# Pooling sums on GpSimd, value loads on the synchronizing engine's queue, and new gates loaded once and turned

## The diff under test

The new rows' gates are loaded in one request, as they lie, and turned by TensorE into their place in place of eight element-wise turning loads and a negation. SP requests the values, the first two right behind the first keys. The running sums are made by GpSimd behind the masks of groups 1 to 6; VectorE keeps the mixing, behind groups 2, 3, 6 and 7. The prompt's scan of gates goes from group 1 to group 8, and the products go to groups 5 to 7 and 9 to 11. The next group's bias is requested behind the values.

```diff
-        turns = [("lc", 0, 0), ("lc", 0, 1)]
+        turns = [("lc", 0, 0), ("lc", 0, 1), ("new", 0, 0)]
...
+        PRODUCTS = {5: (0, 1), 6: (2, 3), 7: (4,), 9: (5, 6), 10: (7, 8), 11: (9,)}
+        STEPS = ((1, 0), (2, 1), (4, 2), (8, 3))
+        ADDS = {1: (0, 0), 2: (0, 1), 3: (1, 0), 4: (1, 1), 5: (1, 2), 6: (1, 3)}
+        MIXES = {2: (0, 0), 3: (0, 1), 6: (1, 2), 7: (1, 3)}
...
-            for b in range(STREAMS):
-                sp.dma_start(nls[HEADS * b:HEADS * (b + 1), PAST:KEYS],
-                             t["logf_s"][NEW * b:NEW * (b + 1), :].rearrange("n h -> h n"),
-                             allow_slow_non_contiguous=True).then_inc(S["f_in"], 16)
+            sp.dma_start(ls[:], t["logf_s"].rearrange("(b n) h -> n b h", n=NEW)).then_inc(S["f_in"], 16)
...
             load_keys(0)
             load_keys(1)
+            load_values(0)
+            load_values(1)
...
+            load_bias(0)
             for g in range(GROUPS):
-                load_bias(g)
                 if g + 2 < GROUPS:
                     load_keys(g + 2)
+                if g >= 2:
+                    load_values(g)
+                if g + 1 < GROUPS:
+                    load_bias(g + 1)
...
-            pool.wait_ge(S["u_in"], 16)
-            load_values(0)
-            load_values(1)
             pool.wait_ge(S["mask_in"], 16 * (HG - 1))
-            add_mask(0)
-            add_mask(1)
-            for g in range(2, GROUPS):
-                load_values(g)
+            def add(n, half, i):
+                step = STEPS[i][0]
+                src, srcs = (sums[:, (i - 1) % 2, :], sumss[:, (i - 1) % 2, :, :]) if i else (z[:, half, :], zs[:, half, :, :])
+                lo = 2 * step - 1
+                dst, dsts = sums[:, i % 2, :], sumss[:, i % 2, :, :]
...
+                if n >= 2:
+                    pool.wait_ge(S["mixed_ready"], min(n - 1, 2))
...
+                pool.tensor_tensor(dst[:, lo:L], src[:, lo:L], src[:, lo - step:L - step], ALU.add).then_inc(S["summed"], 1)
+                pool.tensor_tensor(dsts[:, :, lo:SL], srcs[:, :, lo:SL], srcs[:, :, lo - step:SL - step], ALU.add
+                                   ).then_inc(S["summed"], 1)
+
+            for g in range(GROUPS):
                 add_mask(g)
+                if g in ADDS:
+                    add([*ADDS].index(g), *ADDS[g])
...
-            def level(half, i):
+            def mixing(half, i):
+                step, g = STEPS[i]
+                dve.wait_ge(S["summed"], 2 * ([*ADDS.values()].index((half, i)) + 1))
...
-                link(dve.tensor_tensor(dst[:, lo:L], src[:, lo:L], src[:, lo - step:L - step], ALU.add))
-                link(dve.tensor_tensor(dsts[:, :, lo:SL], srcs[:, :, lo:SL], srcs[:, :, lo - step:SL - step], ALU.add))
...
-                if g == FIRST_LEVEL - 1:
+                if g in MIXES:
+                    mixing(*MIXES[g])
+                if g == 8:
                     dve.tensor_tensor_scan(nf[:], nl[:], zero[0:HEADS, :], 0.0, ALU.add, ALU.add).then_inc(S["nf_ready"], 1)
-                if FIRST_LEVEL <= g < FIRST_LEVEL + len(LEVELS):
-                    level(*LEVELS[g - FIRST_LEVEL])
```

More of the change, by code:

```diff
@@ L1286, in pool_and_streams @@
         lc = sb("o_lc", [P, STREAMS, CT, HEADS])
+        ls = sb("o_ls", [NEW, STREAMS, HEADS])
         nl = sb("o_nl", [HEADS, SEQ])
@@ L1301, in pool_and_streams @@
                  "u_in hist_in w_in lf_in lc_in lc_ready f_in zeroed ready turned taken_dve taken_act chain mixed_ready "
-                 "product y_ready nf_ready nf_stored").split()
+                 "product summed y_ready nf_ready nf_stored").split()
         S = {n: sems("s_" + n) for n in names}
         k_in, v_in, bias_in = ([S[f"{n}_in{i}"] for i in range(2)] for n in ("k", "v", "bias"))
-        turns = [("lc", 0, 0), ("lc", 0, 1)]
+        turns = [("lc", 0, 0), ("lc", 0, 1), ("new", 0, 0)]
         turns += [("u", half, g) for g in range(QT // 4) for half in range(2)]
@@ L1322, in turn_out_of @@
                 return zs[:, half, :, 0:HIST], bank[:, 0:STREAMS * HIST].rearrange("p (b n) -> p b n", n=HIST)
+            if kind == "new":
+                return nls[:, PAST:KEYS], bank[0:STREAMS * HEADS, 0:NEW]
             if kind == "lf":
@@ L1328, in turn_sign @@
         def turn_sign(n):
-            return -1.0 if turns[n][0] in ("lf", "lc") else 1.0
+            return -1.0 if turns[n][0] in ("lf", "lc", "new") else 1.0
         CHUNKS_Y = [(half, 512 * i, min(512 * i + 512, ROWS)) for half in range(2) for i in range(5)]
[L1334 to L1342, removed]
-            for b in range(STREAMS):
-                body(b)
+        PRODUCTS = {5: (0, 1), 6: (2, 3), 7: (4,), 9: (5, 6), 10: (7, 8), 11: (9,)}
+        STEPS = ((1, 0), (2, 1), (4, 2), (8, 3))
+        ADDS = {1: (0, 0), 2: (0, 1), 3: (1, 0), 4: (1, 1), 5: (1, 2), 6: (1, 3)}
+        MIXES = {2: (0, 0), 3: (0, 1), 6: (1, 2), 7: (1, 3)}
         block = ctx.enter_context(nc.Block())
@@ L1374, in load_bias, with load_values @@
                                  t["nF_s"][row:row + 1, :].broadcast_to([NEW, KEYS])).then_inc(bias_in[s], 16)
+            def load_values(g):
+                b, s = divmod(g, 2)
+                cols = slice(s * QKV_W, (s + 1) * QKV_W)
+                wait_past(sp, S["valued"], g - 1)
+                src = t["cache_v"][0, b:b + 1, :, s * HG:(s + 1) * HG, :]
+                sp.dma_start(v_rows[:, s], src.rearrange("o (n p) h d -> p (o n) (h d)", p=P)).then_inc(v_in[s], 16)
+                sp.dma_start(v_new[:, s], t["v_s"][b * NEW:(b + 1) * NEW, cols]).then_inc(v_in[s], 16)
             load_keys(0)
             load_keys(1)
+            load_values(0)
+            load_values(1)
             sp.wait_ge(S["consts"], 2)
@@ L1422, in _ @@
                 pool.memset(count[:, :, i:i + 1], float(i + 1)).then_inc(S["ready"], 1)
[L1424 to L1430, removed]
             def add_mask(g):
@@ L1436, in add_mask @@
                                    ).then_inc(S["bias_ready"], 1)
-            pool.wait_ge(S["u_in"], 16)
-            load_values(0)
-            load_values(1)
             pool.wait_ge(S["mask_in"], 16 * (HG - 1))
-            add_mask(0)
-            add_mask(1)
-            for g in range(2, GROUPS):
-                load_values(g)
+            def add(n, half, i):
[3 more added lines that the diff above has]
+                dst, dsts = sums[:, i % 2, :], sumss[:, i % 2, :, :]
+                if n == 0:
+                    pool.wait_ge(S["taken_dve"], (len(turns) + 1) // 2)
+                    pool.wait_ge(S["taken_act"], len(turns) // 2)
+                else:
+                    pool.wait_ge(S["summed"], 2 * n)
+                if n >= 2:
+                    pool.wait_ge(S["mixed_ready"], min(n - 1, 2))
+                if n == 5:
+                    pool.wait_ge(S["mixed_ready"], 2)
+                pool.tensor_tensor(dst[:, lo:L], src[:, lo:L], src[:, lo - step:L - step], ALU.add).then_inc(S["summed"], 1)
+                pool.tensor_tensor(dsts[:, :, lo:SL], srcs[:, :, lo:SL], srcs[:, :, lo - step:SL - step], ALU.add
+                                   ).then_inc(S["summed"], 1)
+            for g in range(GROUPS):
                 add_mask(g)
+                if g in ADDS:
+                    add([*ADDS].index(g), *ADDS[g])
         @block.scalar
@@ L1474, in pooled @@
             def pooled(g):
-                for n in products_of(g):
+                for n in PRODUCTS.get(g, ()):
                     half, a, b = CHUNKS_Y[n]
@@ L1513, in take @@
                 dve.tensor_scalar(dst, src, turn_sign(n), None, ALU.mult).then_inc(S["taken_dve"], 1)
-            def level(half, i):
-                step, g = ((1, 0), (2, 1), (4, 2), (8, 3))[i]
-                src, srcs = (sums[:, (i - 1) % 2, :], sumss[:, (i - 1) % 2, :, :]) if i else (z[:, half, :], zs[:, half, :, :])
-                lo = 2 * step - 1
+            def mixing(half, i):
+                step, g = STEPS[i]
+                dve.wait_ge(S["summed"], 2 * ([*ADDS.values()].index((half, i)) + 1))
@@ new lines, in mixing @@
+                part = slice(GD * (g % 2), GD * (g % 2) + GD)
+                inv_w = 1.0 / (2 * step)
+                out = z[part, half, HIST:]
+                link(dve.scalar_tensor_tensor(out[:, HIST:SEQ], dst[part, 2 * HIST:L], inv_w,
+                                              out[:, HIST:SEQ], ALU.mult, ALU.subtract))
+                link(dve.tensor_tensor(first[part, :], dst[part, HIST:2 * HIST], count[part, half, :], ALU.mult))
+                link(dve.tensor_tensor(out[:, 0:HIST], first[part, :], out[:, 0:HIST], ALU.subtract))
@@ L1539, in keys @@
+                last = dve.scalar_tensor_tensor(mixs[part, half, :].rearrange("p (b n) -> p b n", n=NEW),
+                                                dsts[part, :, HIST:], inv_w, zs[part, half, :, HIST:],
+                                                ALU.mult, ALU.subtract)
+                last.then_inc(S["mixed_ready"], 1)
```

(29 more changed lines are left out.)

## The computation

```python
# pooling: trailing means over 2, 4, 8, 16 rows, 64 channels each, minus the row itself
for g, w in enumerate(POOL_WINDOWS):
    win_sum = cs[:, end:end + T, sl] - cs[:, end - w:end - w + T, sl]
    count = jnp.minimum(pos + 1.0, float(w))[None, :, None]
    outs.append(win_sum / count - uf[..., sl])
y = jnp.einsum('btgc,gcd->btgd', mixed, w_pool).reshape(B, T, POOL_WIDTH) * pool_scale
...
# streams: forgetting attention over cached and new rows, 12 heads of 64
F_all = jnp.cumsum(jnp.concatenate([past_logf, logf], axis=1), axis=1)
s = q k^T * HEAD_DIM**-0.5 + F_all[query] - F_all[key]      # masked to k_pos <= q_pos
att = softmax(s) v
```

## Where the time went without the edit

| | before |
|---|---|
| time, median of 3 runs | 3363.95 us (3362.82 to 3366.81) |
| profiled execution, its own time | 3356.65 us |
| its span | 3355.2 us |
| PE (TensorE) busy | 3088.6 us (92%) |
| DVE (VectorE) busy | 2069.8 us (62%) |
| ACT (ScalarE) busy | 1537.5 us (46%) |
| POOL (GpSimd) busy | 262.6 us (8%) |
| granted TensorE clock, mean | 0.964 |

### One profiled run, no edit

One profiled execution on the slowest core, in us unless ns is written; L12 is line 12 of the kernel. 1 busy time (PEld: TensorE's weight loads), 2 busy tenths in 40 slices (PEclk: granted clock), 3 DMA queues, 4 the chain that ended last, 5 costly groups with the idle time before them and its releaser, 6 DMA issues. The chain is left out here.

```text
span 3355.2 us, 48244 instructions
## 1 busy us (share of the span) xinstructions
PE 3088.6 (92%) x17260; PEld 2660.6 (79%) x17260; DVE 2069.8 (62%) x3477; ACT 1537.5 (46%) x2618; POOL 262.6 (8%) x274
## 2 busy tenths in 40 slices
PE   4999999468599999998797999999999999999997
PEld 2899999345388888886686999899899888888886
DVE  3656765364298989897465555655655655565554
ACT  2444443223388888886222443444444333333331
POOL 0000000111011212121000000100100100020001
PEclk7999999689799999999998999999999999999999
DMA  5768676679543434331877434533533532353231
GB/s 197 255 240 288 237 252 218 195 240 290 161 123 90 119 88 121 86 85 54 238 220 221 154 125 131 194 125 125 200 125 125 207 99 89 100 200 101 89 99 50
DMA packets 375270, 533.09 MB, mean 159 GB/s; under 512 B 27784, under 2 KB 307856, under 8 KB 368189
## 3 DMA queue, kind: packets, MB, share of 16 engines
q1 hardware_dynamic: 361105, 470.66, 44.9%
q0 software_dynamic: 14016, 60.50, 5.2%
HBM read 410.69 MB, written 107.95 MB: 155 GB/s over the span
## 5 line engine op out<-in xcount | busy, mean ns | idle before, releaser
L2350 PE MATMUL c_psu<-c_hT,c_up_hi 128*128 128x384 f32 (+1 forms) x2560 | 707.0, 357 | 18.3 <-ACTq L2244 18.1
L2295 DVE TENSOR_TENSOR c_ff<-c_ff,c_psd 128x512 f32<-128x512 f32 x544 | 369.7, 686 | 246.7 <-PE c_psd L2363 244.3
L2350 PEld LDWEIGHTS c_psu<-c_hT,c_up_hi 128*128 128x128 f32 x2560 | 471.4, 188 | 62.7 <-issue 19.4
L2350 PE MATMUL c_psu<-c_hT,c_up_lo 128*128 128x384 f32 (+1 forms) x1280 | 456.8, 357 | 0.0
L2236 ACT ACTIVATE c_relu<-c_psu 128x384 f32<-128x384 f32 (+1 forms) x160 | 85.3, 533 | 801.0 <-PE c_psu L2350 801.0
L2363 PE MATMUL c_psd<-c_dn_hi,c_a_hi 128*128 128x512 f32 x1088 | 424.1, 390 | 4.5 <-DVE c_ff L2295 4.5
L2363 PE MATMUL c_psd<-c_dn_hi,c_a_lo 128*128 128x512 f32 x1088 | 424.9, 391 | 0.0
L2363 PE MATMUL c_psd<-c_dn_lo,c_a_hi 128*128 128x512 f32 x1088 | 424.6, 390 | 0.0
L693 PE MATMUL p_psm<-p_whi,p_hT_hi 128*128 128x384 f32 (+1 forms) x952 | 321.6, 338 | 6.4 <-DVE p_split L613 6.4
L693 PE MATMUL p_psm<-p_whi,p_hT_lo 128*128 128x384 f32 (+1 forms) x952 | 315.0, 331 | 0.0
L693 PE MATMUL p_psm<-p_wlo,p_hT_hi 128*128 128x384 f32 (+1 forms) x952 | 310.9, 327 | 0.0
(11 more groups left out here) (247 smaller groups left out, 5342.1 us busy)
## 6 DMA issues: line engine op xcount, KB each, us to landing
c_up_raw<-in_w_up_dram SPq DMA_DIRECT2D x80, 1024.0 KB
c_dn_raw<-in_w_down_dram SPq DMA_DIRECT2D x80, 1024.0 KB
p_raw<-in_w_in_dram SPq DMA_DIRECT2D x24, 1536.0 KB, 7.7
s_krows<-in_cache_k_dram SPq DMA_DIRECT2D x16, 1536.0 KB, 8.2
s_vrows<-in_cache_v_dram POOLq DMA_DIRECT2D x16, 1536.0 KB, 10.2
p_wm<-in_w_mod_dram POOLq DMA_DIRECT2D x16, 1024.0 KB, 5.9
q_split<-p_split SPq DMA_DIRECT2D x34, 384.0 KB, 2.8
k_split<-p_split SPq DMA_DIRECT2D x34, 384.0 KB, 3.1
```

The source lines that it names most:

```text
L2295: dve.tensor_tensor(out, out, ps_d[bank_of(u, p, wide)][:], ALU.add).then_inc(dn_free, 1)
L2350: done = pe.matmul(ps_u[g][:, 0:rows], w[p][:, k, f], x[:, k, 0:rows], start=begin, stop=end)
```

## Timing with the edit

New time over old: 0.9919, so faster.

| | before | after |
|---|---|---|
| time, median | 3363.99 us | 3338.61 us (3334.99 to 3340.27) |
| ratio to before, 95% interval | | 0.9919 (0.9905 to 0.9932) |
| span of the profiled execution | 3355.2 us | 3335.6 us |
| joined stage, first request to last turned output | 256.61 us | 232.05 us |

The kernel became faster by 25.4 us by the medians and by 27 us by the ratio (0.0081 x 3364). The stage is counted from its first request, at 599.25 us before and 602.91 us after, to TensorE's last turned output, at 855.86 and 834.96 us. Its 24.6 us are nearly the whole gain of the medians. The spans of the two profiled executions differ by only 19.6 us, since stages that nothing touched differ by some us between any two executions: all that lies outside this stage took 5.0 us longer in the second (the stage itself began 3.7 us later).

A forecast was written before the change was run, and what follows sets the result against it. TensorE was taken to set the joined stage's pace, except in six of sixteen groups where VectorE's sums hold it up; 16.3 us for sums plus 3 us for the start less 2 us, net 17 us: 3347 us, range 3338 to 3358 us.

The forecast's parts named there:

- Six sums at 2.71 us, 16.3 us: Joined stage, six groups: taking both running-sum additions off VectorE saves 6 x 2.71 = 16.3 us, all inside TensorE's idle time.
- the forecast took 11 us or more for a group: Joined stage: each sum is made at least a group of 11 us or more ahead of its mixing, so VectorE should not wait.
- I give back 2 us: Joined stage: 2 us lost because fast groups come nearer to full DMA engines and GpSimd's additions may hold up VectorE's operations.
- The fear of GpSimd: Joined stage: GpSimd's additions may hold up VectorE's operations; counted within the 2 us given back.
- The products only change groups: Joined stage: the moved products only change groups; no gain or loss was counted for them.
- I count 3 us: Ahead of the groups: one gate load replaces eight holding the queue 4.67 us; requests about 4 us sooner, 3 us counted.
- The values' requests, priced only as a risk: Joined stage: keys, values and next bias share one queue, the bias behind 3 MB (9.4 us); 22 us could come back.
- The way to the other side: Joined stage: fifteen groups each wait 1.5 us for their bias, 22 us come back, ending at 3369 us; slower: 0.07.
- That GpSimd's sum takes 6 to 7 us: Joined stage: GpSimd needed 3.1 us for 1,024 columns, so 6 to 7 us was estimated for a sum of 2,062.
- The scan costs nearly what it cost: Joined stage: the scan of the prompt's gates moves to a later group and costs there what it cost before.

## Afterwards

### Why the prediction was right in direction and too small

The prediction named VectorE's running sums as what holds TensorE up in six groups of the joined stage, forecast 17 us (3347 us, range 3338 to 3358 us), and the kernel gained 25.4 us by the medians, 27 us by the ratio, which puts the time at 3336.7 us against the median before, just under the range.

**Main cause, right.** The gain comes from taking the running sums off VectorE. With the sums alone put back there, the stage took 251.31 us and not 232.05 us, 19.3 us more (17.3 us of it in the six groups), and the kernel's ratio to before went from 0.9919 to 0.9978, 0.59% or 20 us. That is some three quarters of the whole gain. In a mixing group (one in which VectorE also mixes a finished sum with the rows) TensorE waited 5.28 us for VectorE's copy of the keys before the change and 2.19 us after it.

**Where it failed: the sizes in the sum.** It gave back 2 us where 0.9 us were lost, and it put at nothing both what TensorE's work gains when its pauses go and what the moved products (TensorE's multiplications by the pooling weights) give. The forecast was 16.3 us for the running sums and 3 us for the start, less 2 us; in the stage 24.6 us came. The six groups gained 16.4 us while they took in five of the ten products; the groups that gave these products up gained 3.7 us, for which the forecast had nothing; the start gave 3.3 us up to the scores of group 1; the scan of the prompt's gates, moved from group 1 to group 8, lost 0.5 us; group 14 and the end of the stage gave 1.7 us that was not forecast.

- *Six sums at 2.71 us, 16.3 us, "all inside TensorE's idle time".* The idle time was right: TensorE's fell from 33.5 to 17.8 us in the six groups, 15.8 us. What it left out is that TensorE's work itself gets faster when its pauses go. Its busy time in these groups fell by 0.6 us with five products more in them, at a granted clock of 0.91 and not 0.82. One group with a sum, no mixing and no product in either kernel went from 13.68 to 10.06 us, 3.62 us for 2.71 us of work taken away: 2.00 us less idle and 1.62 us less busy for the same work, with the granted clock up from 0.88 to 1.00 (1.00 is 2.4 GHz, the higher of its two levels; a mean below it is a stretch partly at 1.2 GHz). In the first mixing group, where a pause stays, it was 16.78 to 14.07 us, 2.71 us. Also, the forecast took 11 us or more for a group; a plain one takes 10.06 us.
- *"I give back 2 us"* for full DMA engines and for GpSimd holding up VectorE. Of it came only the 0.9 us of late biases told below. The DMA share reached 0.96 in the freed group, and its interval was the 10.06 us of a plain group all the same; the four mixings took 2.26 to 2.27 us, as before. The fear of GpSimd names a real mechanism, which this order of requests avoids: GpSimd's sum begins when the bias lands and is done before the mixing starts. In one group the room was only 0.3 us, so it was luck as well: the forecast did not count it. With the values' requests put back on GpSimd ahead of mask and sum, the two met, the mixing took 2.83 to 3.52 us in three groups and the kernel 3346.78 us; with the requests on GpSimd but behind the sum, mixing took 2.27 us and the kernel 3338.21 us.
- *"The products only change groups", at no gain.* The five intervals that had held all ten products fell from 58.4 to 54.7 us with five of them. Where the others went, two in group 6, a mixing group, cost nothing: its interval was 13.37 us, no longer than the 14.07 and 14.01 us of mixing groups without one. Those in groups 5 and 7 did cost: with all products back in their old groups these two were 1.9 and 1.2 us shorter, the five old intervals 58.4 us again, and in group 6 sum and mixing met, 3.7 us more. The stage was then 7.6 us longer; the time, 0.9935 against 0.9919, is too near to show it. So the products hardly cost less by themselves; they also keep the sum clear of the mixing, which the forecast did not count.
- *"I count 3 us"* for the start of the groups: the first copy of keys came 3.74 us sooner, and the scores of group 1 3.3 us sooner. Most is the one gate load: with the values requested by GpSimd again but the one load kept, the groups started 35.83 us after the stage's first request, with eight loads as well 38.88 us, and 35.04 us in the changed kernel. This term was right.
- *The values' requests, priced only as a risk.* Before, GpSimd masked the last group's bias behind its request for values, 0.87 us after the last scores began; after, 1.5 us ahead of them. Group 14 and the end got 1.7 us shorter. That the requests alone did this was not tried by itself.

**The way to the other side came to under 1 us.** The prediction feared 1.5 us in each of fifteen groups for the next bias, behind keys and values in one queue. VectorE waited for a late bias in two groups only, 13 and 14, for 4.13 and 3.63 us where it waits 3.45 us for the scores alone, 0.9 us in all; in group 2 the bias was masked by 662.90 us and the scores ended at 666.5 us. Where it did come late, with the values' requests on GpSimd ahead of the mask, group 14 took 14.46 us and not 10.06 us. That GpSimd's sum takes 6 to 7 us was an estimate from additions of another stage; it took 3.62 us. The scan costs nearly what it cost: 14.34 us for the group that held it before, 15.00 us after, beside plain groups of 10.06 us.

**What the sums need beside them.** Moving the sums alone gained 12.7 us (3348.12 us, ratio 0.9963), less than the 20 us that putting them back loses, in part because late masks made sums and mixings meet (3.30, 3.19 and 4.20 us in three of four groups). Part of that kernel's loss, and of the one with the values' requests ahead of the sums, lies at the end of the stage (14.4 to 14.5 us against 10.34 us), where TensorE's granted clock was 0.77 in both and 1.00 in the changed kernel. TensorE took 10.6 and 10.7 us there for work that took it 7.46 us in the changed kernel. The kernel before had the same order of requests and the clock at 1.00 there; why the clock fell in these two was not tried.

### What to carry to other kernels

Work that VectorE does ahead of what TensorE waits for can be worth more than its own time: read the interval of a group with and of one without it from the trace, granted clock included (here 3.62 us for 2.71 us). When elementwise work on two on-chip inputs goes to GpSimd, place it where VectorE reads PSUM, and see what GpSimd waits for ahead of it; a request in front of it can move it onto VectorE's own two-input operations. Work for TensorE that can go anywhere may be free in a group where TensorE waits, as two products were here in one group; in the two other groups with a sum that took some, they cost 1.2 and 1.9 us, so each place has to be measured.

### What the runs showed of the hardware

GpSimd's addition and VectorE's operation on two inputs in SBUF (the on-chip memory) don't share: the second stands until the first has ended. With the products back in their old groups, a mixing of 2.27 us took 4.19 us when it began 2.06 us before the end of GpSimd's sum, and GpSimd's addition of 0.47 us then took 2.50 us. It holds for small ones too: with the values' requests behind the sums, a mask of 0.21 us took 3.67 us because it began in the scan (these are VectorE's line and GpSimd's, by the timeline of that kernel):

```profile
745.92 4.40 DVE L1626 TENSOR_TENSOR_SCAN o_nf<-o_nl,o_zero 12x2048 f32<-12x2048 f32 x1
...
746.67 3.67 POOL L1432 TENSOR_TENSOR s_bias<-s_bias,s_mask 96x16 f32<-96x16 f32 x1 [3.22 <-DMA s_bias<-nF_s]
```

VectorE's addition of the bias to the scores, which has one input in PSUM (where TensorE writes its results) and one in SBUF, was not touched: it took 1.24 us beside GpSimd's sum as without it. The Trainium skill has this rule, in SBUF — State Buffer, "Who interferes with whom": an operation of VectorE with two SBUF inputs and one of GpSimd that reads SBUF lock each other out for a whole instruction, by which starts first. The traces agree, to 0.2 us.

The same sum took 2.30 us on VectorE and 3.62 us on GpSimd, 1.57 times as long. The Trainium skill, GPSIMD Engine Reference, "Engine selection", says about twice for two inputs; by the measurement it is less here. The sum of the largest window, shifted by 8 columns, took 4.51 to 4.53 us on GpSimd in the runs that had it there, and 2.28 us on VectorE; why was not tried.
